# Row maxima ahead of k1's low halves, and the gate's broadcast ahead of gm1: four pieces of order in an eight-core decoder layer

**Trace summary.** How to read it: one execution, slowest core, us unless ns; L and a number is a source line. 1 busy time by engine, 2 the same in 40 slices (tenths; PEclk the granted TensorE clock), 3 DMA queues, 4 the chain that set the end, 5 groups by cost and what they waited for, 6 DMA issues and landing times.

```text
span 389.3 us, 5049 instructions; the slowest of 8 cores (379.7 to 389.3 us)
## 1 busy us (share of the span) xinstructions
PE 349.0 (90%) x1848; PEld 287.2 (74%) x1848; DVE 285.3 (73%) x424; ACT 249.6 (64%) x365; POOL 56.0 (14%) x64
## 2 busy tenths in 40 slices
PE   0879799999959999999888969999999999969993
PEld 0667577779948888878666748888888888957682
DVE  0665977846389988699997987457497777675875
ACT  3865565246375556987557997687797756763742
POOL 3410000300002799910000000000000000110000
PEclk9999999999969999999999969999999999997998
DMA  7999943007794101175999978154549885697801
GB/s 187 324 336 335 343 138 108 2 0 217 215 262 173 48 8 54 56 247 166 272 295 293 300 264 262 55 170 162 178 145 303 293 267 218 183 320 214 310 2 54
DMA packets 28146, 75.70 MB, mean 194 GB/s; under 512 B 2901, under 2 KB 11093, under 8 KB 26586
## 3 DMA queue, kind: packets, MB, share of 16 engines
q1 hardware_dynamic: 27834, 74.85, 60.0%
q10 hardware_dynamic: 288, 0.52, 0.4%
HBM read 74.84 MB, written 0.52 MB: 194 GB/s over the span
## 4 chain that ended last, share of the span: by engine, by line
PE 60%; DMA 11%; issue 11%; DVE 7%; SPq 7%; ACT 2%; POOL 0%; POOLq 0%; ACTq 0%; DVEq 0%
PE pp L482 17%; PE pp L483 16%; PE pp L484 16%; DMA raw<-weights 11%; SPq L432 4%; PE pp L592 3%; PE pp L558 2%; DVE acc L1301 2%; PE pp L625 2%; SPq L423 2%; DVE x_lo L1597 2%; DVE w_lo L401 1%; SPq L436 1%; PE pp L701 1%; DVE ht_lo L1338 1%
## 5 line engine op out<-in xcount | busy, mean ns | idle before, releaser
L401 DVE TENSOR_TENSOR w_lo<-raw,w_hi 128x1024 fp32r<-128x1024 f32 x84 | 98.7, 1221 | 18.1 <-ACT w_hi L395 17.3
L395 ACT ACTIVATE w_hi<-raw 128x1024 fp32r<-128x1024 f32 x84 | 84.8, 1053 | 23.7 <-DMA raw<-weights 22.6
L482 PE MATMUL pp<-ht_hi,w_hi 128*128 128x512 f32 x128 | 52.5, 410 | 1.8 <-ACTq L928 1.2
L483 PE MATMUL pp<-ht_lo,w_hi 128*128 128x512 f32 x128 | 50.9, 398 | 0.0
L484 PE MATMUL pp<-ht_hi,w_lo 128*128 128x512 f32 x128 | 50.7, 396 | 0.0
L482 PE MATMUL pp<-w_hi,ho_hi 128*128 128x512 f32 x104 | 43.7, 420 | 6.5 <-DVE w_lo L401 6.3
L484 PE MATMUL pp<-w_hi,ho_lo 128*128 128x512 f32 x104 | 42.0, 404 | 0.0
L483 PE MATMUL pp<-w_lo,ho_hi 128*128 128x512 f32 x104 | 42.0, 404 | 0.0
L1393 DVE SCALAR_TENSOR_TENSOR keys<-pp,vec,keys 128x1021 f32<-128x1021 f32 (+2 forms) x24 | 30.8, 1282 | 0.9
L482 PEld LDWEIGHTS pp<-ht_hi,w_hi 128*128 128x128 f32 x128 | 24.7, 193 | 8.3 <-issue 1.9
L482 PEld LDWEIGHTS pp<-w_hi,ho_hi 128*128 128x128 f32 x104 | 20.2, 194 | 13.8 <-issue 8.0
(11 more groups left out here) (255 smaller groups left out, 707.8 us busy)
## 6 DMA issues: line engine op xcount, KB each, us to landing
raw<-weights SPq DMA_DIRECT2D x92, 512.0 KB, 6.1
ada_tile<-ada SPq DMA_DIRECT2D x12, 1024.0 KB, 13.1
x_in<-x SPq DMA_DIRECT2D x8, 512.0 KB, 10.6
x<-x SPq DMA_DIRECT2D x8, 512.0 KB, 10.9
aside_raw<-weights SPq DMA_DIRECT2D x8, 512.0 KB, 6.7
fin_w<-final_w SPq DMA_DIRECT2D x1, 512.0 KB, 9.2
res<-x SPq DMA_DIRECT2D x1, 512.0 KB, 10.6
vec<-vec_pack ACTq DMA_DIRECT2D x1, 256.0 KB, 4.2
```

What stands on the lines that cost most here:

```text
L395: act.activation(w_hi[s][:, :, :], raw[s][:, :, :], ACT.Copy).then_inc(hi_made, 1)
L401: dve.tensor_tensor(w_lo[s][:, :, :], raw[s][:, :, :], w_hi[s][:, :, :].bitcast(F32), ALU.subtract).then_inc(lo_made, 1)
L482: pe.matmul(o, lh, rh, start=first, stop=False)
L483: pe.matmul(o, lh, rl, start=False, stop=False)
```

**Timings so far.**

| | us |
|---|---|
| median of three runs (lowest, highest) | 388.01 (386.9, 402.11) |
| the profiled execution, its own time | 391.08 |
| its span, slowest core (core 7) | 389.3 |
| spans of cores 0 to 6 | 386.1, 380.8, 387.2, 385.6, 384.0, 379.7, 381.2 |
| PE busy on core 7 | 349.0 (90%) |
| DVE, ACT, POOL busy on core 7 | 285.3, 249.6, 56.0 |
| mean granted TensorE clock of core 7 | 0.971 |

**Task.**

```python
h = rmsnorm(x, norm_w) * (1 + scale) + shift          # scale, shift, gate = silu(c) @ w_ada + b_ada
aq, ak, av, az, mq, mk, mv, mo, mz, mi, mf, ga, gm = split(h @ w_in)
y_att = (window_attention(rope(aq), rope(ak), av, sinks) * silu(az)) @ w_att_branch
mq = silu(causal_conv(mq, conv_q)); mk = silu(causal_conv(mk, conv_k)) * 256 ** -0.5
hm = mlstm_chunkwise(mq, mk, mv, mi + b_i, log_sigmoid(mf + b_f))   # running maxima m of the gates
hm = rmsnorm_per_head(hm) * m_norm_w * sigmoid(mo)
y_m = (hm * silu(mz)) @ w_m_branch
merged = sigmoid(ga) * y_att + sigmoid(gm) * y_m
out = rmsnorm(x + gate * (merged @ w_out), final_norm_w)
```

**Modification.** Three edits of order; no instruction is added or removed.

First place, DVE: of k1's low halves only unit 0 stays ahead of `m_row`, `m_top` and `m_first`, the other three go behind them. ACT: `query_in(2)` goes between the high halves of units 1 and 2, `query_in(3)` behind unit 3, and `key_out(2)` behind both. Tail, PE: the gate's broadcast goes ahead of `gm1_part(0)`. ACT and DVE: the half `hmt0` (`hm_high(0)`, `hm_low(0)`) goes ahead of wm0's unit 1; on ACT the squares of heads 2 and 3 then also stand ahead of that unit.

```diff
             turn_tiles("hmt0", h_out, 0)
+            emptied(pe, "gate")
+            pe.wait_ge(gate_stepped, UNITS * GATE_STEPS)
+            for half in range(2):
+                filled(pe.matmul(bank(BANKS["gate"][half]), ones[:, :], gate_acc[:, half * HALF:(half + 1) * HALF], start=True, stop=True), "gate", half)
             gm1_part(0)
             branch_part(0, 0)
             pe.wait_ge(h_made_out, 4)
             turn_tiles("hmt1", h_out, 4)
             branch_part(1, 0)
-            emptied(pe, "gate")
...
@@ ACT
-            split_high(act, "k1")
+            split_high(act, "k1", (0, 1))
+            query_in(2)
+            split_high(act, "k1", (2, 3))
+            query_in(3)
             key_out(2)
-            query_in(2)
-            query_in(3)
...
-            split_high(act, "wm0", (0, 1))
+            split_high(act, "wm0", (0,))
+            hm_high(0)
             square_head(2)
             square_head(3)
-            hm_high(0)
+            split_high(act, "wm0", (1,))
             split_high(act, "wm1", (0, 1))
...
@@ DVE
-            split_low(dve, "k1")
+            split_low(dve, "k1", (0,))
             full(dve, "row_t")
...
+            split_low(dve, "k1", (1, 2, 3))
             convolve_query(0)
...
-            split_low(dve, "wm0", (0, 1))
+            split_low(dve, "wm0", (0,))
             hm_low(0)
+            split_low(dve, "wm0", (1,))
             head_out(1)
```

More of the change, by code:

```diff
@@ L842, in _ @@
             branch_part(1, 0)
-            emptied(pe, "gate")
-            pe.wait_ge(gate_stepped, UNITS * GATE_STEPS)
-            for half in range(2):
-                filled(pe.matmul(bank(BANKS["gate"][half]), ones[:, :], gate_acc[:, half * HALF:(half + 1) * HALF], start=True, stop=True), "gate", half)
             branch_part(0, 1)
```

**Effect.** Faster: a run takes 1.1% less time than it did.

The changed kernel takes **384.63 us** (median of four runs, 383.8 to 385.01) against 388.01 before: a ratio of 0.9893, 95% interval 0.9858 to 0.9928, so 1.1% faster, which is less than the 2% that the prediction called a difference. The two medians alone differ by 3.4 us, 0.9%, which lies within that interval. The forecast was 384.3 us, with a range of 380.8 to 387.6. The profiled execution took 385.01 us; its span is 383.2 us, and the slowest core is now core 0 (core 7: 380.6).

What follows compares the result with a forecast made beforehand. PE, busy 349.0 of core 7's 389.3 us, was taken as the bound, its idle time and lost clock as the gain. 389.3 - 1.4 - 5.4 = 382.5, plus 1.8 gives 384.3 us, range 380.8 to 387.6.

Steps and rivals of the forecast that it cites:

- The waits of the first place: Query tiles to key tile: waits for `m_first` and banks 2 and 3 go; a stall of about 2.9 us for `row_em` appears.
- The first term: First place: transposes 3.7 us earlier, less 2.3 us if the clock falls behind the new stall; 1.4 us taken, bounds 0 to 3.7.
- the 2 us at which the prediction would have called itself wrong: Sign of failure: PE waiting elsewhere for DVE for more than 2 us.
- the clock stays up: At 113 us the stall of 2.9 us leaves PE's clock high: up to 2.3 us more gain, 382.0 us; chance 0.15.
- The prediction's pair of rows: Middle, same instruction, both idle 3.19 us: core 7's next matmul took 0.76 us (lower clock), core 1's 0.47 (clock kept).
- The tail: From `hmt0` on: first quarter starts without a stall at full clock, and `gm1_part(1)` comes 5.4 us earlier on core 7.
- from there DVE sets the pace: Tail behind the first quarter: DVE's chain of 13.4 us, about 0.3 for hand-overs, starts `gm1_part(1)` at 362.6 us.
- core 0's term: Tail on core 0: a core whose stall kept the clock wins its stall, 2.3 us; core 7 wins 5.4.
- The sum: Core 7: 389.3 - 1.4 - 5.4 = 382.5 us; core 0: 382.4; slow cores near 382.5, plus 1.8 gives 384.3.
- Only half arrives: Middle's stream lands as before (385.7 us), or the slowest core's tail stall is only 1.0 us (387.0 us); chance 0.20.
- Late loads: Tail: wm1's units 2 and 3, loaded later, hold the last quarter, 395.1 us if the stream took 17 us; chance 0.03.
- The edit does not bite: First place: PE waits there for something else; with a tail of core 0's kind too, 386 us; chance 0.04.

Runs made afterwards that it cites:

- e5: Kernel before with only DVE's part of the first place (row maxima ahead of k1's second to fourth low halves); ratio 0.9993 to before.
- e6: Kernel before with only ACT's part of the first place (`query_in(2)` between k1's high halves); ratio 0.9961 to before.
- e1: The first place's edits alone, with the tail of the kernel before; ratio 0.9959 to before.
- e7: Changed kernel with the chain of `row_em` put ahead of the first two query convolutions on DVE; ratio 0.9892 to the kernel before.
- e8: Changed kernel with 11 added matmuls, results unused, filling PE's wait for `row_em`; ratio 0.9854 to the kernel before.
- e11: e7 with kv's units 0 to 2 made high and low earlier on ACT and DVE; no ratio, all eight executions at a lower clock.
- e4: Kernel before with only `hmt0`'s two halves moved ahead of wm0's second unit on ACT and DVE; ratio 0.9988 to before.
- e2: Kernel before with the three tail edits alone; ratio 0.9936 to before.
- e3: Kernel before with only the gate's broadcast moved ahead of `gm1_part(0)` on PE; ratio 0.9969 to before.
- e9: Changed kernel with mo0's units 0 and 1 made high before az's SiLUs and low before the first softmax; ratio 0.9910 to the kernel before.
- e12: e11 with the gate's first sums put ahead of the own masks on POOL; no ratio, nine of ten executions at a lower clock, the tenth 389.55 us.

**Why the prediction was right, and where it was not.**

**The waits of the first place: right.** No wait at L734, the key tile at full clock right behind it (from 107.0 on core 0; on core 7, forecast from 107.8, L734 runs at 107.64), `m_first` ahead of PE, a new wait for `row_em` of 2.91 us on core 0 and 2.34 on core 7 (2.9 forecast). row_g is 3.9 us earlier on the mean (3.7). e5 and e6 confirm that both edits are needed.

**The first term, 1.4 us: near, for other reasons than given.** e1 measures 1.6 us (0.5 to 2.8). The prediction took 3.7 less 2.3 for a fallen clock and called the rest of the way free. In the trace the clock's price at `key_query(0)` is 1.2 us on the mean (8.0 behind row_g in place of 6.8), from 0 on three cores to 3.2 on core 0. And the way was not free. **The step that failed is the sentence that from `key_query(0)` to the last value chunk PE is the engine waited for**, apart from the stream. On cores 3, 5 and 6, which kept their clock and so ran ahead, PE waits at kvo; here core 3:

```profile
167.63 0.47 PE L482 MATMUL pp<-w_hi,ho_hi 128*128 128x512 f32 x1 [1.91 <-DVE w_lo L401]
```

The 1.91 to 1.94 us on these three are just under the 2 us at which the prediction would have called itself wrong. Cores 1, 2, 4 and 7 wait 0.4 to 0.5 us there, and before the change no core waits more than 0.15. The gain shrinks from 3.9 us (row_g) to 2.7 (`key_query(0)`) to 1.9 (kvo). That 1.4 came out near 1.6 is in part luck: the clock's price was taken 1.1 us too high, and the 0.8 us lost at kvo were not in the sum. e7, e8 and e11 show that kv's low halves in the lists of DVE and ACT hold it there, with the load behind POOL's sums next. A core that falls to the lower clock pays at the key tile; one that does not pays at kvo. That is why the rival "the clock stays up" (382.0 us) could not have come true by the clock alone: with the clock held up on every core (e8) kvo is 0.3 us earlier, not 1.2.

**What the clock does after a stall.** Behind the wait for `row_em` five of eight cores fell to the lower level and three did not; with the wait filled (e8) none did. The Trainium skill, "TensorE: Matmul & The Clock Gate", section "Part 1: The HAM clock gate", says that the lower rate is the default and that activity releases it. By that rule the moved stall takes its slow stretch along, as the prediction took it, and the trace bears it out in part. The prediction's pair of rows, the first matmul behind the stall ahead of mo0, was thin evidence: on four cores that matmul took 0.47 to 0.59 us and the lower level followed it. Core 1, which it named, did stay up.

**The tail: right in its mechanism.** No wait for `hm_t_lo`, the gate's rows directly behind the transposes, `gm1_part(1)` 18.3 us behind the start of `hmt0` on every core; counted as in the forecast, from the end of the transposes, 17.8 on core 7 (18.7 forecast, 24.1 before). The chain counted for DVE from wm0's second unit on took 14.5 us there and not 13.4, since DVE waited 1.03 us for the other `hm_t_hi`, which the sum left out. It began 3.2 us behind the transposes and not 5.0, since wm0's load was earlier in this execution. And "from there DVE sets the pace" holds in part only, as PE's own work is nearly as long: one wait of 1.09 us for a low half stands where several of 0.5 to 1 us were expected. That the gate's place also held ACT's list (e4) was not in the prediction. On core 7 the stretch is 6.2 us shorter (5.4 forecast), on core 0 2.4 (2.3). e2 measures 2.5 us for the time, which is core 0's term and not core 7's. e3 shows what made core 7's large: the lateness of wm0's load, which varies by execution. In e1, e5 and e6, with the old tail as well, core 7 took 20.5, 22.3 and 21.1 us and not 24.4, and in e5 and e6 other cores took longer. In the changed tail no core had wm0's first unit so late as core 7 before, so the 18.7 us for such a core was not put to the test.

**The sum: near, and in part by luck.** 382.5 for the slowest span; it is 383.2, on core 0 (382.4 forecast for it). But core 0 won 2.9 us and not 3.7: its `hmt0` comes 0.4 us earlier and not 1.4, as its clock cost 3.2 us. Core 7 won 8.7 and not 6.8: its `hmt0` comes 2.6 us earlier. The prediction stood the median on core 0 and the profiled execution on core 7, and both halves as measured, 1.6 and 2.5 us, lead from 388.0 to 383.9. Which core is slowest changes between executions, since the loads of the middle vary: mo0 to `hmt0` takes 114.6 to 116.0 us over the cores of the changed kernel and 114.6 to 118.4 in e1, and kvo to mo0 takes 54.3 us on core 6 of the changed kernel, where ACT waits 10 us for loads from kvo to `hmt0`, and 59.1 on core 0, where it waits 18.

**The rivals.** "Only half arrives" fell with e1 and e2. "Late loads" fell with the row at 353.16: wm1's units 2 and 3 are there when ACT wants them; the waits on loads that follow, 0.25 and 0.18 us, are gm1's. "The edit does not bite" fell with the first fence.

**What to carry to other kernels.**

Where two waits with ends close together stand in series, cost the edit of both or leave it; one alone showed 0 and 1.0 us of 3.9 at the place itself. A gain in a first stage should be followed to the next place where another engine's list, or a load behind a third engine's work, has a fixed time: here 3.9 us became 1.9 within some 50 us, and removing the new wait (e7, e8) or a later one (e9) gave nothing that could be measured. When work is moved into a gap, look also at who waits for its result: the gate's matmuls filled PE's gap and, with ACT's copy of them, set ACT's list free (e4). On POOL the room was not free (e12).

**What the runs showed of the hardware.**

- **DVE slows while POOL computes.** Six steps of a scalar-tensor-tensor, 128x128, took 1.92 us alone and 5.26 beside POOL's tensor-tensor rows (e12, core 0; 8.93 on core 2), while POOL's row took 3.66 us (3.61 in the changed kernel). In e11 three low halves took 5.16 us on DVE beside POOL's sums (core 5), and four took 4.62 in the changed kernel with POOL idle (core 0, at 227 us). There POOL lost too: its fourth sum took 1.61 us and not 0.73. The Trainium skill, "SBUF — State Buffer", section "Who interferes with whom", says that a VectorE instruction with two inputs in SBUF contends with a GpSimd instruction that reads SBUF; both of DVE's instructions here have two, and the rows agree.
- **The same stall ends at either clock.** Ahead of mo0 PE idles 3.18 or 3.19 us on every core before the change: on three (0, 2, 7) the first matmul behind it is already at the lower level (0.77, 0.77, 0.76 us), on four (3 to 6) it takes 0.47 to 0.59 and the lower level follows one to six matmuls later, on core 1 none of its first 14 is at the lower level. The shorter stalls for `row_em` do not sort by length either: 1.74 us was followed by the lower level on core 1, 1.92 us on core 5 was not.
